# Making all eight expert heads for every token at once, with tile 0's last projection and norm ahead of the first head

**Profile.** The page is one execution under the profiler, slowest core; times in us unless marked ns, Lnnn a source line. Parts: engine busy times, 40 slices in busy tenths (PEclk is TensorE's granted clock), DMA queues, the critical chain, the costliest instruction groups (busy, mean ns, idle before and its releaser), DMA issues.

```text
span 1208.7 us, 13408 instructions
## 1 busy us (share of the span) xinstructions
PE 1056.9 (87%) x4644; PEld 594.7 (49%) x4644; DVE 667.0 (55%) x1704; ACT 447.5 (37%) x1269; POOL 388.7 (32%) x382
## 2 busy tenths in 40 slices
PE   6999999899999997999999898887778778877776
PEld 5778876665697675544454454322223222222111
DVE  2362236456411338666576667676767666666454
ACT  3232220334122223444443445345434443444343
POOL 0510004550000002534453355463444344444330
PEclk9999999999999998999999999999999999999989
DMA  8421232743996779999999999999999999999994
GB/s 329 141 105 36 70 108 77 295 150 120 358 397 261 320 235 362 426 428 426 427 426 426 426 427 426 427 427 426 427 426 427 426 427 427 426 427 426 426 427 185
DMA packets 62069, 403.75 MB, mean 334 GB/s; under 512 B 8561, under 2 KB 11569, under 8 KB 15409
## 3 DMA queue, kind: packets, MB, share of 16 engines
q0 software_dynamic: 43520, 306.24, 60.4%
q1 hardware_dynamic: 16176, 94.56, 20.6%
q10 hardware_dynamic: 2304, 2.10, 0.5%
HBM read 396.92 MB, written 5.42 MB: 333 GB/s over the span
## 4 chain that ended last, share of the span: by engine, by line
PE 56%; DMA 29%; ACT 9%; DVE 3%; issue 1%; POOL 1%; SPq 0%; ACTq 0%; POOLq 0%; DVEq 0%
PE ps L1236 21%; DMA near<-peer_uv,idx 14%; PE ps L691 14%; DMA far<-peer_uv,idx 11%; PE ps L699 7%; DMA W<-ca_wv 2%; ACT dg L1580 2%; PE ps L820 2%; ACT L1560 1%; PE ps L1219 1%; ACT L1571 1%; DVE near L2161 1%; DMA W<-w_out 1%; ACT wv L1575 1%; DMA W<-ca_wq 1%
## 5 line engine op out<-in xcount | busy, mean ns | idle before, releaser
L1236 PE MATMUL ps<-near,dg 128*128 128x512 f32 (+1 forms) x896 | 439.1, 617 | 79.7 <-ACT dg L1580 79.6
L2251 POOL DMA_INDIRECT near<-peer_uv,idx x224 | 251.1, 1121 | 409.7 <-PE ps L1236 300.3
L2161 DVE CUSTOM_DVE_ANT_0 near<-near,XN 128x1024 f32<-128x1024 f32 x206 | 252.0, 1223 | 136.8 <-DMA near<-peer_uv,idx 136.4
L1236 PEld LDWEIGHTS ps<-near,dg 128*128 128x128 f32 (+1 forms) x896 | 157.0, 187 | 294.8 <-ACT dg L1580 158.5
L691 PE MATMUL ps<-xT,W 128*128 128x288 f32 (+2 forms) x896 | 188.5, 349 | 4.7 <-DMA W<-ca_wq 1.7
L691 PEld LDWEIGHTS ps<-xT,W 128*128 128x128 f32 x896 | 145.9, 192 | 76.6 <-issue 57.7
L1571 ACT ACTIVATE gl<-act 128x1 f32<-128x1 f32 x288 | 58.0, 202 | 322.5 <-DVE act L2161 322.2
L1236 PE MATMUL ps<-far,dg 128*128 128x512 f32 (+1 forms) x256 | 125.4, 623 | 31.0 <-ACT dg L1580 31.0
L1580 ACT ACTIVATE dg<-const,wv 128x128 f32<-128x128 f32 (+1 forms) x288 | 113.1, 393 | 9.4
L1236 PEld LDWEIGHTS ps<-far,dg 128*128 128x128 f32 (+1 forms) x256 | 41.1, 176 | 114.3 <-ACT dg L1580 72.7
L2251 POOL DMA_INDIRECT far<-peer_uv,idx x64 | 67.5, 1054 | 83.3 <-PE ps L1236 76.3
(11 more groups left out here) (404 smaller groups left out, 1107.9 us busy)
## 6 DMA issues: line engine op xcount, KB each, us to landing
W<-w_in SPq DMA_DIRECT2D x11, 1024.0 KB, 4.8
W<-peer_wq SPq DMA_DIRECT2D x11, 1024.0 KB, 8.8
W<-w_out SPq DMA_DIRECT2D x8, 1024.0 KB, 7.1
MR<-mk_s SPq DMA_DIRECT2D x8, 1024.0 KB, 9.6
W<-ca_wq SPq DMA_DIRECT2D x8, 1024.0 KB, 8.0
MR<-mv_s SPq DMA_DIRECT2D x8, 1024.0 KB, 10.6
W<-ca_wo SPq DMA_DIRECT2D x8, 1024.0 KB, 7.3
W<-ca_wk SPq DMA_DIRECT2D x4, 1024.0 KB, 5.0
```

The source lines that it names most:

```text
L1236: ins = mm(PS[0:m, 2 + 2 * t + half, :], dg[:, n % DGS, 0:m], row(n)[:, D + half * 512:D + (half + 1) * 512], start=False, stop=False, ski ...
L2161: V.tensor_tensor_reduce(out=u, in0=u, in1=x, scale=1.0, scalar=0.0, op0=ALU.mult, op1=ALU.add, accum_out=M["act"][:, par, k:k + 1]).then_ ...
L2251: G.indirect_dma_start(row(n), None, io["peer_uv"], bass.IndirectOffsetOnAxis(ap=M["idx3"][:, it % 3, k:k + 1], axis=0))\
```

**Timings so far.**

| what | before |
|---|---|
| median of 3 runs | 1212.82 us (1212.75 to 1217.62) |
| the profiled execution | 1210.61 us, its span 1208.7 us |
| TensorE busy | 1056.9 us (87%) |
| VectorE / ScalarE / GpSimd busy | 667.0 / 447.5 / 388.7 us |
| gather queue | 306.24 MB of 403.75 MB in all |
| moved between 560 and 1150 us | 427 GB/s, DMA engines' busy share 1.01 |
| granted TensorE clock, mean | 0.984 |

**Computes.**

```python
q = (xt @ wq).reshape(PEER_BLOCK, PEER_HEADS, 2, PEER_DK // 2)      # 8 heads
s = jnp.einsum('phcd,hcnd->phcn', q, keys)
top_s, top_i = lax.top_k(s, PEER_TOPK)                              # 16 of 128, twice
cand_s = (top_s[:, :, 0, :, None] + top_s[:, :, 1, None, :]).reshape(PEER_BLOCK, PEER_HEADS, 256)
cand_i = (top_i[:, :, 0, :, None] * N_KEYS + top_i[:, :, 1, None, :]).reshape(PEER_BLOCK, PEER_HEADS, 256)
best_s, best_j = lax.top_k(cand_s, PEER_TOPK)
e_idx = jnp.take_along_axis(cand_i, best_j, axis=-1)
gate = jax.nn.softmax(best_s, axis=-1)
act = jax.nn.gelu(jnp.einsum('pd,phkd->phk', xt, u_tab[e_idx]), approximate=False)
return jnp.einsum('phk,phkd->pd', gate * act, v_tab[e_idx])         # then residual and final norm
```

**Modification.** Heads 0 to 7 are made once, for all 288 rows. Tile 0's last two projection blocks, its residual sum and its norm move ahead of head 0, and the second set of three heads in rounds 5 and 6 is gone. Selection for head 0 now finds its best eight experts first, from the 8 by 8 best candidates, and hands these to the first eight gathers; the other eight follow. Selection for head 1 moves into round 0, beside head 2's. Besides: the first transfer is now x and not the constants; cross-attention's keys and values are read back earlier, and some loads change places; the norm before cross-attention stands one block earlier, and TensorE waits for its transposed copy at the block that reads it; some fillers (gaps filled with projection products) change size; a norm of the gated mixer runs inside the sample attention on ScalarE; the very last gather is split in u and v; and the last final norm is done in halves, with its table fetched ahead.

```diff
-    + blocks("ca_wo", "T", "A", range(4)) + blocks("ca_wo", "T", "B", range(2))
-    + blocks("peer_wq", "F", "A", range(1)) + blocks("ca_wo", "T", "B", range(2, 4))
-    + blocks("peer_wq", "F", "A", range(1, 3)) + blocks("peer_wq", "F", "all", range(3, 8))
-    + blocks("peer_wq", "F", "B", range(3))
+    + blocks("ca_wo", "T", "A", range(4)) + blocks("ca_wo", "T", "B", range(4))
+    + blocks("peer_wq", "F", "all", range(8))
 )
-OUT_A, OUT_B, Q_A, Q_B, O_A, O_B, O_C, H_B = 20, 24, 28, 32, 36, 40, 43, 52
-HEAD_A = (42, 45, 46, 47, 48, 49, 50, 51)
+OUT_A, OUT_B, Q_A, Q_B, O_A, O_B, O_C = 20, 24, 28, 32, 36, 40, 42
+HEAD = tuple(range(44, 52))
...
-        + [("stat", (0, 2)), ("lin", OUT_B + 2), ("lin", OUT_B + 3), ("norm", (0, (1, 2))), ("stat", (0, 0))]
-        + [("lin", Q_A + i) for i in range(4)] + [("norm", (0, (0,)))] + [("lin", Q_B + i) for i in range(4)]
+        + [("stat", (0, 2)), ("lin", OUT_B + 2), ("norm", (0, (1, 2))), ("lin", OUT_B + 3), ("stat", (0, 0))]
+        + [("lin", Q_A + i) for i in range(3)] + [("norm", (0, (0,))), ("lin", Q_A + 3)] + [("lin", Q_B + i) for i in range(4)]
         + [("scross_k", None), ("cross", None), ("scross_v", None)] + [("lin", O_A + i) for i in range(4)]
         + [("stat", (1, 1)), ("lin", O_B), ("part", 1), ("ahead", (O_B + 1, 3)), ("stat", (1, 2)), ("norm", (1, (1,))),
            ("lin", O_B + 1), ("norm", (1, (2,)))]
-        + [("lin", HEAD_A[0]), ("score", (0, "A")), ("lin", O_C), ("lin", O_C + 1), ("first", 0), ("stat", (1, 0))]
-        + [("lin", HEAD_A[1]), ("score", (1, "A")), ("lin", HEAD_A[2]), ("score", (2, "A"))]
-        + [("residual", 1), ("norm", (1, (0,))), ("first", 1)]
+        + [("lin", O_C), ("lin", O_C + 1), ("stat", (1, 0)), ("norm", (1, (0,)))]
+        + [("lin", HEAD[0]), ("score", 0), ("lin", HEAD[1]), ("score", 1), ("first", 0), ("lin", HEAD[2]), ("score", 2)]
+        + [("residual", 1), ("first", 1)]
...
-        return [HEAD_A[3 + it]] if it < 5 else [H_B, H_B + 1] if it == 5 else [H_B + 2] if it == 6 else []
+        return [HEAD[3 + it]] if it < 5 else []
...
     def _(sp):
+        sp.dma_start(M["x"][:, 0, :], io["x_all"][0:P, :]).then_inc(S.sem("x0_in"), 16)
         sp.dma_start(M["const"][:, 0:CFIRST], io["const"][:, 0:CFIRST]).then_inc(S.sem("const0_in"), 16)
-        sp.dma_start(M["x"][:, 0, :], io["x_all"][0:P, :]).then_inc(S.sem("x0_in"), 16)
...
+
+        def sample_keys(b):
+            sp.dma_start(MR[:, b, :], io["mk_s"][b]).then_inc(S.sem(f"mr{b}_in"), 16)
+
         sp.wait_ge(*at("pe_sa", ("o", 1)))
-        sp.wait_ge(*at("dve_sg", ("y", 2)))
         for j in range(2):
             sp.wait_ge(S.sem(f"out_stage{j}"), 16 * 8)
+        sp.dma_start(MK[:], io["o_memk"]).then_inc(S.sem("mk_in"), 16)
+        sp.dma_start(MV[:], io["o_memv"].rearrange("(k p) n -> p k n", p=P)).then_inc(S.sem("mv_in"), 16)
+        sp.wait_ge(*at("dve_sg", ("y", 2)))
         for t, (t0, m) in enumerate(TILES):
             sp.dma_start(X1[0:m, t, :], io["x_all"][t0:t0 + m, :]).then_inc(S.sem("X1_in"), 16)
+        load_block(23)
         for r in range(3):
             sp.dma_start(gr[:, r, :], io["gains"][r:r + 1, :].to_broadcast([P, D])).then_inc(S.sem("gr_in"), 16)
-        sp.dma_start(MK[:], io["o_memk"]).then_inc(S.sem("mk_in"), 16)
...
+        load_block(23)
...
+            elif b in (Q_A, Q_B):
+                pe.wait_ge(*at("act_nx", (0, 2 if b == Q_A else 0, 1)))
...
-                gap(("x", c), (11, 5)[c])
+                gap(("x", c), (13, 5)[c])
...
-            if tiles != (1,):
+            if i == 1 and tiles != (1,):
...
+        def score(h):
...
-            tiles = (1, 2) if who == "A" and h < 3 else (1, 2, 0) if who == "A" else (0,)
+                pe.wait_ge(*at("act_s", h - 1))
+            pe.wait_ge(*at("act_lin", ("unit", LAST[HEAD[h]])))
             for c in range(2):
-                for t in tiles:
+                for t in (1, 2, 0):
...
+                if n == SLOTS - 1:
+                    pe.wait_ge(S.sem("last_v_in"), 16)
                 for half in range(2):
                     ins = mm(PS[0:m, 2 + 2 * t + half, :], dg[:, n % DGS, 0:m], row(n)[:, D + half * 512:D + (half + 1) * 512],
                              start=False, stop=False, skip_group_check=True)
+                    if n == SLOTS - 1 and half == 0:
+                        ins.then_inc(*inc("pe_v", "half"))
...
+        def finish_last():
+
+            gs = M["gs"]
+            A(stat[:, 31:32], cst("eps")[:, 0:1], ACT.Sqrt)
+            for half, step in enumerate(("half", SLOTS - 1)):
+                act.wait_ge(*at("pe_v", step))
+                A(XN[0:TS, 2, half * 512:(half + 1) * 512], PS[0:TS, 6 + half, :], ACT.Square,
+                  accum_out=gs[0:TS, 6 + half:7 + half]).then_inc(*inc("act_fin", ("sq", 2, half)))
+            act.wait_ge(*at("act_fin", ("sq", 2, 1)))
+            act.wait_ge(*at("dve_fin", "bias"))
+            A(gs[0:TS, 10:11], gs[0:TS, 7:8], ACT.Sqrt, scale=1.0 / D, bias=gs[0:TS, 6:7])\
+                .then_inc(*inc("act_fin", ("rms", 2)))
 
...
+            def experts(lo, hi, wide):
+
+                n_k = hi - lo
+                V.tensor_scalar(bji[:, 0, lo:hi], bj[:, 0, lo:hi], wide.bit_length() - 1, None, ALU.logical_shift_right)
+                done(V.tensor_scalar(bji[:, 1, lo:hi], bj[:, 0, lo:hi], wide - 1, None, ALU.bitwise_and))
+                yield
+                dve.wait_ge(*now("dve_tk"))
+                done(V.tensor_copy(bjf[:, :, lo:hi], bji[:, :, lo:hi]))
+                yield
+                dve.wait_ge(*now("dve_tk"))
+                for c in range(2):
+                    ins = TT(eq[:, c, lo:hi, 0:wide], bjf[:, c, lo:hi].unsqueeze(2).to_broadcast([P, n_k, wide]),
+                             cst("iota16")[:, 0:wide].unsqueeze(1).to_broadcast([P, n_k, wide]), ALU.is_equal)
+                done(ins)
+                yield
+                dve.wait_ge(*now("dve_tk"))
+                for c in range(2):
+                    ins = TT(eq[:, c, lo:hi, 0:wide], eq[:, c, lo:hi, 0:wide],
+                             tif[:, c, 0:wide].unsqueeze(1).to_broadcast([P, n_k, wide]), ALU.mult)
+                done(ins)
+                yield
+                dve.wait_ge(*now("dve_tk"))
+                done(V.tensor_reduce(ef[:, :, lo:hi], eq[:, :, lo:hi, 0:wide], X, ALU.add))
+                yield
+                dve.wait_ge(*now("dve_tk"))
...
+            if n == 0:
+                done(ins)
+                TT(flat[:, 0:64].rearrange("p (a b) -> p a b", a=8), ts[:, 0, 0:8].unsqueeze(2).to_broadcast([P, 8, 8]),
+                   ts[:, 1, 0:8].unsqueeze(1).to_broadcast([P, 8, 8]), ALU.add).then_inc(*inc("dve_tk"))
+                dve.wait_ge(*now("dve_tk"))
+                V.tensor_copy(tif[:, :, 0:8], ti[:, :, 0:8])
+                done(V.max(bs[:, par, 0:8], flat[:, 0:64]))
+                yield
+                dve.wait_ge(*now("dve_tk"))
+                done(V.max_index(bj[:, 0, 0:8], bs[:, par, 0:8], flat[:, 0:64]))
+                yield
+                dve.wait_ge(*now("dve_tk"))
+                yield from experts(0, 8, 8)
+                STT(idx3[:, 0, 0:8], ef[:, 0, 0:8], float(NK), ef[:, 1, 0:8], ALU.mult, ALU.add)\
+                    .then_inc(*inc("dve_idx", "first"))
+                for c in range(2):
+                    ins = V.match_replace(cur2[:, c, :], ts[:, c, 0:8], SA[:, n, c, :], -3e38)
...
+            lo = 8 if n == 0 else 0
+            yield from experts(lo, TOPK, TOPK)
...
-            for i, _ in enumerate(topk(n)):
-                if n == 0 and i in (5, 10):
-                    add_units(O_C + i // 10)
             if n:
                 shares(0)
+                return
+            for _ in topk(n):
+                pass
+
+        def both(first, second):
+
+            yield from topk(first)
+            yield from topk(second)
...
-            later = topk(it + 2) if it + 2 < NIT else iter(())
+            later = both(1, 2) if it == 0 else topk(it + 2) if it + 2 < NIT else iter(())
...
-                next(later, None)
+                for _ in range(1 if it else 2 if k >= 2 else 0):
+                    next(later, None)
...
+        def finish_last():
+
+            for half in range(2):
+                cols = slice(half * 512, (half + 1) * 512)
+                dve.wait_ge(*at("act_fin", ("sq", 2, half)))
+                if half == 0:
+                    V.tensor_scalar(gs[0:TS, 6:7], gs[0:TS, 6:7], 1.0 / D, EPS, ALU.mult, ALU.add)\
+                        .then_inc(*inc("dve_fin", "bias"))
+                ins = TT(X1[0:TS, 2, cols], PS[0:TS, 6 + half, :], gr[0:TS, 2, cols], ALU.mult)
+            ins.then_inc(*inc("dve_fin", "scaled"))
+            dve.wait_ge(*at("act_fin", ("rms", 2)))
+            link(V.reciprocal(gs[0:TS, 14:15], gs[0:TS, 10:11]))
+            dve.wait_ge(*at("dve_fin", "scaled"))
+            V.tensor_scalar(X1[0:TS, 2, :], X1[0:TS, 2, :], gs[0:TS, 14:15], None, ALU.mult)\
```

(148 more changed lines are left out.)

4 lines of the change are left out of this document (2 added, 2 removed).

**Estimate beforehand.** DMA engines were taken to bound the kernel from the first gather on. The terms 12 - 8 - 5 - 3 gave -4 us, so 1208.5 us, range 1201 to 1216: no change by the half-per-cent bound, leaning to faster.

**Effect.** Run time went up by 0.71%.

The changed kernel took 1224.27 us (median of 4 runs, 1220.92 to 1224.65) against 1212.84 us: slower, ratio 1.0071 with a 95% interval of 1.0048 to 1.0094. (Ratios here are estimated from all runs of both kernels; the quotient of the two medians is 1.0094.) Forecast were 1208.5 us, and at most 1216.

What follows compares the result with a forecast made beforehand.

Steps and rivals of the forecast that it cites:

- 12 us later for the new order of the heads: Up to the first gather: projection blocks, norm and larger heads ahead of it, less quicker selection, delay it about 12 us.
- 8 us back: Behind the first gather: three 1 MB blocks not reloaded and three or four fewer left to move return about 8 us.
- 5 us won ahead: Ahead of the first gather: earlier loads, the norm's waits and x first, with the fillers, save 5 us.
- 3 us at the tail: At the kernel's end: no 1.28 us table load, half the last square and half the last gather's wait save 3 us.
- waits that would go: TensorE's waits on w_out, 1.6 us idle, and ca_wq, 1.7 us, should be removed by earlier loads.
- The two blocks: Two projection blocks now ahead of head 0 were to take 7.2 us.
- selection of eight: Ahead of the first gather: finding only eight from 64 candidates was estimated at 4.2 us, against 9.1 us before.
- The named danger: After the first gather: TensorE frees first buffers some 20 us later, DMA idles; 10 us lost, about 1219 us; slower: chance 0.10.

**Why the prediction was wrong.**

The forecast was a sum: the first gather 12 us later for the new order of the heads, 8 us back for fewer bytes, 5 us won ahead of it, 3 us at the tail, so 4 us faster. The kernel became slower, 1224.27 against 1212.84 us.

**The main cause.** The first gather of expert rows started 22.9 us later, at 483.2 and not 460.3 us, and only 9.0 us came back behind it. Two delays make up the 22.9 us, and either alone makes the kernel slower: with only the parts of the change that act ahead of the heads the kernel took 1218.79 us (ratio to the kernel before 1.0047, 1.0025 to 1.0069), with only the new heads, selection and tail 1219.32 us (1.0046, 1.0026 to 1.0066).

**The step that failed: 5 us won ahead of the heads.** It was a loss of 8.9 us in the profile until the first block of w_out, the mixers' output projection (9.8 with the parts ahead alone), and from there to the first gather the new loads and the norm's new place gained 0.5 us, not 4. The forecast counted waits that would go, and they did not: TensorE's waits at the blocks of w_out and ca_wq, 3.3 us before, were 4.0 in the changed kernel. And it took the fillers, projection products that TensorE works off in gaps, for free. They were the loss: put back to their old sizes in the changed kernel, the time was 1217.22 us (1.0036), not to be told from the 1219.32 us with everything ahead of the heads put back; as the only change to the kernel before, they took it to 1225.73 us (1.0081, 1.0055 to 1.0107).

What is seen of how they cost it: filler products come from one fixed stock. Four more of them in the recurrent mixer lie in its path. With the new fillers alone, the mixer's products with the samples' state start at 211.8 and not 209.5 us, the granted clock at 1.00 until then. The loads of the last weights behind it are issued at 226.0 us and not 220.6, and at the attention of the sample tokens, ahead of w_out, the delay is 9.6 us. Four fewer are left for the pause there: TensorE waited 2.8 us and went on at 1.2 GHz (granted clock 0.50 from 302 to 306 us), its next 16 records took 1.94 us and not 1.07, and the delay grew to 17.3 us. In the changed kernel that pause was 1.0 us and the clock stayed whole there, so that its loss lies ahead of it: 9.8 us at the same place, of which the old fillers gave 4.2 back. That the pause is shorter because the gated mixer's norm was moved is likely, but this pairing wasn't tried by itself. Nor does the loads' delay hang on the fillers alone: in the changed kernel with the old fillers they were issued at 225.4 us, in an execution whose clock was 0.50 from 198 to 201 us and from 216 to 219.

**The clock.** In the changed kernel TensorE was busy for 4.0 of the 6 us from 224 to 230 us, with no single wait above 1.3 us, and the clock then stood at 0.50 for 10 us; in the kernel before it stayed at 1.00 until 240.7 us and was back at 244. The activity ahead doesn't tell the two apart: with only the parts ahead of the heads TensorE was busy for 4.1 of the same 6 us, and the clock stayed at 1.00 until 241 us. The Trainium skill (TensorE: Matmul & The Clock Gate, Part 1) has the lower rate as the default, which activity lifts, and says that the same kernel meets a different number of slow matmuls from run to run. With the first agrees that four useless products in a wait of 3.54 us kept the clock at 1.00 (below). The runs agree with the second: over 13 runs of the kernel before, the mean granted clock was 0.972 to 0.984; the five runs at 0.981 or more took 1212.1 to 1212.8 us, the five at 0.977 or less 1216.2 to 1218.8. In 19 more runs of it the medians of two such groups were 1212.2 and 1215.4 us. With x as the first transfer, the first products ran slowly in two of three profiled kernels (26.20 and 25.02 us for 23.55), with the constants first in none of five.

**Right: 12 us for the new order.** The profile has 13.9 us (173.7 against 159.8 us from w_out to the first gather, with the parts ahead undone). The two blocks were sized well, 7.2 us; selection of eight took 3.6 us for the 4.2 estimated. What was missing is the clock: TensorE waits 3.54 us for tile 0's norm, and then transposes in 1.97 us and makes head 0 in 9.4 us. With four useless products in that wait they took 1.09 and 8.03 us, and the granted clock, 0.50 from 453 to 456 us without them, was 1.00.

**Near in size: 8 us back and 3 at the tail.** The stretch behind the first gather is 9.5 us shorter with the heads' order and tail alone, for the 11 of the forecast. The tail, from TensorE's last product to the end, fell from 6.6 to 4.7 us (1208.7 less 1202.1, and 1222.6 less 1217.9), so 1.9 and not 3; the other 7.6 are left for the bytes (403.75 less 400.59 MB, 7.4 us at 427 GB/s).

**The named danger, buffers freed too late.** It didn't come where it was put: from 500 to 520 us the DMA engines moved 428 GB/s. It showed later and smaller: 411 GB/s from 640 to 680 us, where before it was 426, some 1.5 us. GpSimd's waits ahead of its gathers from 500 to 720 us, 127 us in all, end with TensorE's expert products, which free the buffers; that the shortage comes from less weight traffic behind the first gather is likely and wasn't tried. With the wait for the norm filled the first gather came 2.1 us earlier and the profile has 6.4 us of this shortage, but TensorE's clock was 0.50 from 700 to 704 us in that execution. The time, 1218.36 us, can be told neither from 1219.32 nor from 2.1 us less: whether an earlier first gather still buys its full worth stays open.

So the order of the heads costs 13.9 us and returns 9.5, a net loss of 4.4 us by the profiles (5.6 us by the ratio); the rest is lost ahead of it, by the fillers as far as the runs can tell. Which share of the fillers' loss is the clock and which the longer path stays open: the clock's spells differ from execution to execution. The clock's mean alone doesn't account for it: a run with the new fillers alone at a mean clock of 0.976 took 1224.05 us, one of the kernel before at 0.976 took 1216.17.

**What to carry to other kernels.**

Where the work that fills waits comes from a fixed stock, price a bigger filler by the path that it lengthens and by the wait that it leaves empty later, and look at the granted clock there, not only at the wait. A wait that one load ends is not gone when that load comes earlier: find what would end it next. Where the end is the first gather's start plus a transfer at full rate, everything ahead of that start counts in full, so ask first for whom the work ahead of it is done; of tile 0's projections and norm the first gathers, which are tile 1's, need nothing. And the bytes that are saved behind the start count only while the buffers are freed fast enough; here that cost some 1.5 us.

**What was not expected of the hardware.**

The clock's column does not tell all: between 13 and 18 us it says 1.00 in every profile, and yet TensorE, busy without a gap, passed 11 records in the changed kernel and 15 in the kernel with only the parts ahead of the heads, where the kernel with the old first transfer passed 18 in 4.3 busy us; the first 48 products took 26.20, 25.02 and 23.55 us. And new sizes of a few fillers, four products more in one stage among over 4000 matmul records, moved whole runs by 10 us (ratio 1.0081), with a spell of the half clock as far as 80 us behind them.
